# Queries projected by columns, split once, and laid out on the partitions by small transfers

**Profile.** One profiled execution on the slowest core, in us unless ns is written; L12 is line 12 of the kernel. 1 busy time (PEld: TensorE's weight loads), 2 busy tenths in 40 slices (PEclk: granted clock), 3 DMA queues, 4 the chain that ended last, 5 costly groups with the idle time before them and its releaser, 6 DMA issues.

```text
span 412.3 us, 5344 instructions; the slowest of 8 cores (409.5 to 412.3 us)
## 1 busy us (share of the span) xinstructions
PE 394.5 (96%) x2007; PEld 333.2 (81%) x2007; DVE 280.3 (68%) x469; ACT 196.4 (48%) x298; POOL 59.6 (14%) x109
## 2 busy tenths in 40 slices
PE   1999999999999999999999999999999989998994
PEld 1999987888887888888888888888888779797783
DVE  1887977999999729837224162267468989988342
ACT  4857946717664563274044341022044986964120
POOL 0030203602011200300021010200110131322000
PEclk9999999999999999999999999999999999999998
DMA  7999944556798695100484402000110420692011
GB/s 182 309 285 325 349 133 147 209 147 179 273 284 252 243 299 186 53 0 0 105 303 156 172 7 103 6 19 2 51 52 3 163 91 0 205 295 95 21 51 51
DMA packets 18113, 59.85 MB, mean 145 GB/s; under 512 B 1948, under 2 KB 2600, under 8 KB 17960
## 3 DMA queue, kind: packets, MB, share of 16 engines
q1 hardware_dynamic: 17368, 58.21, 43.5%
q10 hardware_dynamic: 720, 1.30, 1.3%
HBM read 55.31 MB, written 4.20 MB: 144 GB/s over the span
## 4 chain that ended last, share of the span: by engine, by line
PE 82%; DVE 5%; issue 5%; ACT 4%; DMA 3%; POOL 1%; SPq 0%; DVEq 0%; POOLq 0%; ACTq 0%
PE banks L1695 54%; PE banks L1798 16%; PE banks L1724 4%; PE banks L1910 3%; PE banks L1768 3%; DVE scores L1311 2%; DMA conv_back<-conv_spill 2%; DMA own_all<-own_first 2%; PE banks L1930 1%; ACT scores L958 1%; DVE probs L1341 1%; DVE late_lo L1139 1%; ACT probs_t L968 1%; ACT late_hi L996 0%; POOL o_rstd L1103 0%
## 5 line engine op out<-in xcount | busy, mean ns | idle before, releaser
L1695 PE MATMUL banks<-kv_hi,x_parts 128*128 128x512 f32 x320 | 99.0, 390 | 0.0
L1695 PEld LDWEIGHTS banks<-kv_hi,x_parts 128*128 128x128 f32 x320 | 59.7, 188 | 12.2
L1695 PE MATMUL banks<-kv_lo,x_parts 128*128 128x512 f32 x160 | 62.3, 389 | 0.0
L1798 PE MATMUL banks<-x_parts,kv_hi 128*128 128x512 f32 x192 | 59.5, 391 | 0.0
L1220 DVE SCALAR_TENSOR_TENSOR conv_out<-conv_in,small,conv_out 128x256 f32<-128x256 f32 x120 | 49.0, 478 | 0.0
L1139 DVE TENSOR_TENSOR w_lo<-w_raw,w_hi 128x1024 fp32r<-128x1024 f32 x36 | 43.2, 1220 | 7.3 <-ACT w_hi L729 7.2
L729 ACT CAST w_hi<-w_raw 128x1024 fp32r<-128x1024 f32 x35 | 36.3, 1049 | 19.7 <-DMA w_raw<-w_early 19.4
L1798 PEld LDWEIGHTS banks<-x_parts,kv_hi 128*128 128x128 f32 x192 | 35.7, 188 | 7.5
L1695 PE MATMUL banks<-w_hi,own_hi 128*128 128x512 f32 x96 | 38.1, 397 | 0.0
L1695 PE MATMUL banks<-w_lo,own_hi 128*128 128x512 f32 x96 | 37.8, 394 | 0.0
L1695 PE MATMUL banks<-w_hi,own_lo 128*128 128x512 f32 x96 | 37.8, 394 | 0.0
(11 more groups left out here) (180 smaller groups left out, 715.6 us busy)
## 6 DMA issues: line engine op xcount, KB each, us to landing
w_raw<-w_early SPq DMA_DIRECT2D x35, 512.0 KB, 5.8
x_raw<-x_cols SPq DMA_DIRECT2D x16, 512.0 KB, 4.8
late_raw<-w_late SPq DMA_DIRECT2D x12, 512.0 KB, 4.8
kv_raw<-w_early SPq DMA_DIRECT2D x8, 512.0 KB, 15.0
rows_early<-x_rows SPq DMA_DIRECT2D x8, 512.0 KB, 6.1
rows_late<-x_rows SPq DMA_DIRECT2D x8, 512.0 KB, 6.2
b_raw<-w_early SPq DMA_DIRECT2D x4, 512.0 KB, 16.4
gate_spill<-gate_piece SPq DMA_DIRECT2D x4, 512.0 KB, 5.5
```

The costliest lines, as they stand in the source:

```text
L1695: done = nc.tensor.matmul(out, a, w, start=first and part == 0, stop=last and part == 2)
L1798: done = nc.tensor.matmul(out.rearrange("p (a b n) -> p a b n", a=2, b=2), w[:, k, cols], x, start=k == 0 and part == 0, stop=k == KD - 1 ...
```

**Old kernel.**

| what | value |
|---|---|
| time, median of 3 | 413.55 us |
| the profiled execution's own time | 414.09 us |
| its span, slowest core (all cores) | 412.3 us (409.5 to 412.3) |
| TensorE matmuls busy | 394.5 us, 96% |
| VectorE, ScalarE, GpSimd busy | 280.3, 196.4, 59.6 us |
| granted TensorE clock of the cores | 0.996 to 0.998 |
| from 313 to 336 us: PE, DVE, ACT busy | 21.98, 20.83, 18.03 us |
| from 336 to 362 us: PE, DVE, ACT busy | 25.06, 24.07, 19.24 us |

**Task.**

```python
h = rmsnorm(x, norm_pre_g[l])                     # x: 2048 x 1024
proj = h @ w_in[l]
u_c, z_c, q, k, v, z_a, g = split_cols(proj)      # q: 512 columns
q = q.reshape(B, S, N_HEADS, 2, HEAD_DIM)         # 4 heads, 2 maps, 64
...
sc = jnp.einsum('bqhmd,bshmd->bhmqs', qi, k).astype(jnp.float32) * scale
bias = -slopes[:, None, None, None] * dist[None, None]
sc = jnp.where(allowed[None, None, None], sc + bias[None], -jnp.inf)
p = jax.nn.softmax(sc, axis=-1)
p = p[:, :, 0] - lam * p[:, :, 1]
return jnp.einsum('bhqs,bshv->bqhv', p.astype(v.dtype), v)
```

**Change tried.** The queries are projected with channels on the partitions, as the z projection is (`own_channels`), four heads of 2 x 128 tokens. ScalarE scales each head out of its bank, VectorE multiplies by the tokens' norms, and once, well ahead of the attention, in the place of token tiles that are used up by then, ScalarE rounds all of them to `q_hi` and VectorE subtracts to `q_lo`. Eight transfers of 64 partitions x 512 bytes per step copy the parts to `q_parts`, twice on the partitions, one or two steps ahead of their use; they are issued by SyncE's queue between the loads of the late weights. The transposes, the copies on GpSimd and the splits of each step go. `masks` moves to the last part of `values`, and the load of `post_g` waits for the last of the transfers.

```diff
@@ -142,7 +142,7 @@
     def values_of(g):
         return [("v", t) for t in range(GROUP * g, GROUP * (g + 1))]
 
-    jobs = [("zc", c) for c in range(CT)] + tokens(0) + own("q")
+    jobs = [("zc", c) for c in range(CT)] + tokens(0) + [("q", c) for c in range(CT)]
     jobs += tokens(1) + own("za") + own("g0") + own("g1") + own("g2") + own("g3")
     jobs += tokens(2) + [("r_t", 1)] + tokens(3) + own("conv_t") + by_columns(1, (0, 1)) + own("conv_back") + by_columns(1, (2, 3))
     jobs += [("yc", i, half) for i in range(OWN) for half in range(2)] + values_of(1)
@@ -151,15 +151,13 @@
 
 
 def last_jobs():
-    jobs = [("v", SEAM - 2), ("q_t", 0), ("q_t", 1), ("v", SEAM - 1)]
+    jobs = [("v", SEAM - 2), ("v", SEAM - 1)]
     for s in range(2):
-        jobs += scores_of(s) + [("q_t", s + 2), ("v", SEAM + s)]
+        jobs += scores_of(s) + [("v", SEAM + s)]
     for s in range(2, STEPS):
         mine = scores_of(s)
         turns = [("p_t", s - 2, g) for g in range(key_blocks(s - 2))]
         jobs += mine[:FRONT[s]] + turns[:TURNED] + mine[FRONT[s]:] + turns[TURNED:]
-        if s + 2 < STEPS:
-            jobs.append(("q_t", s + 2))
         jobs.append(("pv", s - 2))
 
     last = STEPS - 1
@@ -296,7 +294,7 @@
     out_rstd = fixed("out_rstd", [P, OWN])
     place[0] = (place[0] + 63) // 64 * 64
     q_raw_at = place[0]
-    q_raw = fixed("q_raw", [P, OWN, D_CONV])
+    q_raw = fixed("q_raw", [P, N_HEADS, OWN * P])
     attn_gate = fixed("attn_gate", [P, OWN, D_CONV])
     k_rows = fixed("k_rows", [P, 2, BANK])
 
@@ -317,8 +315,10 @@
     distance = mem.at("distance", distance_at, [P, SEQ])
     q_parts_at = rx + 8 * KB
     q_parts = mem.at("q_parts", q_parts_at, [P, 2, MAPS, 2, P], F32R)
-    masks = mem.at("masks", rx + 12 * KB, [P, BANK])
-    q_twice = mem.at("q_twice", rx + 14 * KB, [P, 2, MAPS, 2, HEAD_DIM])
+
+
+    q_hi = mem.at("q_hi", rx + 12 * KB, [P, N_HEADS, OWN * P], F32R)
+    q_lo = mem.at("q_lo", q_raw_at, [P, N_HEADS, OWN * P], F32R)
     r0 = r1 + 96 * KB
     assert mem.base + r0 + 64 * KB <= nc.sbuf_usable_end, (mem.base + r0 + 64 * KB, nc.sbuf_usable_end)
 
@@ -326,6 +326,7 @@
     keys = mem.at("keys", r1, [P, N_HEADS, MAPS, SEQ], F32R)
     values_at = r1 + 64 * KB
     values = mem.at("values", values_at, [P, TILES, D_CONV])
+    masks = mem.at("masks", values_at + 28 * KB, [P, BANK])
     kv_hi = [mem.at(f"kv_hi{n}", r0 + 32 * KB * n, [P, KD, BANK], F32R) for n in range(2)]
     kv_lo = [mem.at(f"kv_lo{n}", r0 + 32 * KB * n + 16 * KB, [P, KD, BANK], F32R) for n in range(2)]
     kv_raw = [mem.at(f"kv_raw{n}", r0 + 32 * KB * n + 16 * KB, [P, KD, BANK]) for n in range(2)]
@@ -499,6 +501,9 @@
 
     def group_columns(g):
         return slice(GROUP * P * g, GROUP * P * (g + 1))
+
+    def spread_turn(s):
+        return 16 * 4 * MAPS * (s // 2 + 1)
 
     def own_cols(i):
         return slice(i * SEG + PAD, (i + 1) * SEG)
@@ -671,10 +676,35 @@
                 sp.wait_ge(probs_ready, map_parts(STEPS - 2))
             sp.dma_start(late_raw[n][:, :], dram["w_late"][n, :, :]).then_inc(late_loaded[n], 16)
 
-        for n in range(6):
-            load_late(n)
-
-        sp.wait_ge(q_doubled, STEPS)
+        def spread_query(s):
+
+            if s >= 2:
+
+                wait_filled(sp, ("s", s - 2, *pieces(s - 2)[-1]))
+            i, h = step_tile(s), step_head(s)
+            for part, q in enumerate((q_hi, q_lo)):
+                for m in range(MAPS):
+                    rows = q[m * HEAD_DIM:(m + 1) * HEAD_DIM, h, i * P:(i + 1) * P].bitcast(F32)
+                    for r in range(2):
+                        sp.dma_start(q_parts[r * HEAD_DIM:(r + 1) * HEAD_DIM, s % 2, m, part, :].bitcast(F32), rows)\
+                            .then_inc(q_spread[s % 2], 16)
+
+        sp.wait_ge(q_lo_ready, 1)
+        spread_query(0)
+        spread_query(1)
+        load_late(0)
+        load_late(1)
+        spread_query(2)
+        spread_query(3)
+        load_late(2)
+        load_late(3)
+        spread_query(4)
+        load_late(4)
+        load_late(5)
+        for s in range(5, STEPS):
+            spread_query(s)
+        for s in range(STEPS - 2, STEPS):
+            sp.wait_ge(q_spread[s % 2], spread_turn(s))
         sp.dma_start(post_g[:, :], dram["norm_post"].to_broadcast((P, D_MODEL))).then_inc(post_g_loaded, 16)
 
         for n in range(6, LATE_CHUNKS):
@@ -804,9 +834,18 @@
         def turn_norms(g):
 
             wait_filled(act, ("r_t", g))
-            if g >= 2:
+            if g == 1:
+
+                act.wait_ge(q_scaled, N_HEADS)
+            else:
                 act.wait_ge(rstd_stored, 16 * (g - 1))
             nc.scalar.copy(rstd_turned[0:GROUP, :], bank(("r_t", g))[0:GROUP, 0:P]).then_inc(drains(("r_t", g)), 1)
+
+        def split_query():
+
+            act.wait_ge(q_scaled, N_HEADS)
+            wait_filled(act, ("v", 11))
+            nc.scalar.copy(q_hi[:, :, :], q_raw[:, :, :]).then_inc(q_hi_ready, 1)
 
 
         act.dma_start(own_first, dram["own_first"]).then_inc(first_own_loaded, 16)
@@ -863,8 +902,10 @@
         split_x(2)
         measure(2)
         split_w(Z_ATTN, (0, 1))
-        for i in range(OWN):
-            project_out(("q", i), i, q_raw[:, i, :], ACT.Copy)
+        for h in range(N_HEADS):
+            wait_filled(act, ("q", h))
+            nc.scalar.activation(q_raw[:, h, :], bank(("q", h))[:, 0:OWN * P], ACT.Copy, scale=Q_SCALE / slope(h))\
+                .then_inc(drains(("q", h)), 1)
 
         split_w(Z_ATTN, (2, 3))
         scale_keys(1)
@@ -939,16 +980,9 @@
         split_x(12)
         split_x(13)
         turn_norms(3)
+        split_query()
         for h in range(N_HEADS):
             split_columns(3, h)
-
-        def split_query(s):
-            if s >= 2:
-
-                wait_filled(act, ("s", s - 2, *pieces(s - 2)[-1]))
-            wait_filled(act, ("q_t", s))
-            turned = bank(("q_t", s))[:, 0:MAPS * P].rearrange("p (m c) -> p m c", m=MAPS)
-            nc.scalar.copy(q_parts[:, s % 2, :, 0, :], turned).then_inc(q_hi_ready, 1)
 
         def exps(s, maps=range(MAPS)):
             n = key_blocks(s) * BANK
@@ -995,12 +1029,8 @@
             act.wait_ge(late_loaded[n], 16)
             nc.scalar.copy(late_hi[n][:, :], late_raw[n][:, :]).then_inc(late_hi_ready, 1)
 
-        split_query(0)
-        split_query(1)
-        split_query(2)
         split_late(0)
         exps(0)
-        split_query(3)
         for s in range(2, STEPS):
             exps(s - 1, (0,))
             if s not in COPIES_BETWEEN:
@@ -1010,8 +1040,6 @@
             copy_probs(s - 2)
             if s in COPIES_BETWEEN:
                 exps(s - 1, (1,))
-            if s + 2 < STEPS:
-                split_query(s + 2)
             for n in LATE_IN_STEP.get(s, ()):
                 split_late(n)
         measure_out(STEPS - 3)
@@ -1103,25 +1131,7 @@
             nc.gpsimd.tensor_tensor(o_rstd[:, s:s + 1], o_var[:, s:s + 1], minus_half[:, 0:1], ALU.pow)\
                 .then_inc(o_rstd_ready, 1)
 
-        def double_query(s):
-
-            if s >= 2:
-
-                wait_filled(pool, ("q_t", s - 2))
-            i, h = step_tile(s), step_head(s)
-            wait_drained(pool, ("q", i))
-            rows = q_raw[:, i, h * P:(h + 1) * P].rearrange("p (m d) -> p m d", m=MAPS)
-            for m in range(MAPS):
-                done = nc.gpsimd.tensor_scalar(q_twice[:, s % 2, m, :, :],
-                                               rows[:, m, :].unsqueeze(1).broadcast_to([P, 2, HEAD_DIM]),
-                                               Q_SCALE / slope(h), 1.0, ALU.mult, ALU.mult)
-            done.then_inc(q_doubled, 1)
-
-        for s in range(5):
-            double_query(s)
         for s in range(2, STEPS):
-            if s + 3 < STEPS:
-                double_query(s + 3)
             if s >= 3:
                 make_out_rstd(s - 3)
 
@@ -1292,11 +1302,16 @@
                                                keys[high, h, m, group_columns(g)].bitcast(F32), ALU.subtract)
             done.then_inc(kt_lo_ready, 1)
 
-        def split_query(s):
-            job = ("q_t", s)
-            dve.wait_ge(q_hi_ready, s + 1)
-            turned = bank(job)[:, 0:MAPS * P].rearrange("p (m c) -> p m c", m=MAPS)
-            subtract_high(q_parts[:, s % 2, :, 1, :], turned, q_parts[:, s % 2, :, 0, :], drains(job))
+        def scale_query(h):
+
+            wait_drained(dve, ("q", h))
+            cols = rstd_cols[:, :].rearrange("p (i n) -> p i n", i=OWN)[:, :, PAD:SEG]
+            rows = q_raw[:, h, :].rearrange("p (i n) -> p i n", i=OWN)
+            nc.vector.tensor_tensor(rows, rows, cols, ALU.mult).then_inc(q_scaled, 1)
+
+        def split_query():
+            dve.wait_ge(q_hi_ready, 1)
+            subtract_high(q_lo[:, :, :], q_raw[:, :, :], q_hi[:, :, :], q_lo_ready)
 
         def add_distance(s, b, m):
 
@@ -1540,6 +1555,8 @@
         split_w(GATE3, (2, 3))
         conv_taps(27, 29)
         split_w(CONV_OUT, (0, 1))
```

(21 more changed lines are left out.)

**Effect.** Run time went down by 0.68%.

The kernel takes 410.68 us (median of 5 runs, 410.28 to 412.05) against 413.9 us before in the same comparison. The ratio is 0.9932 with a 95% interval of 0.9915 to 0.9948, so the change makes it faster by 0.68% (0.52% to 0.85%), about 2.8 us.

What follows compares the result with a forecast made beforehand. TensorE bounds nearly everywhere (96% busy); from about 313 us VectorE, ScalarE and TensorE hand over to each other. 413.55 + 0.33 - 0.9 - 1.2 = 411.8 us, 411.7 with a ScalarE split gone; range 410.5 to 413.0.

Steps and rivals of the forecast that it cites:

- The loop's term: Attention loop: each of four more steps loses a transpose pair or VectorE's split from the chain, 4 x 0.3 = 1.2 us.
- One or the other: Attention loop: per step, either the transpose pair (0.22 us) or the split on VectorE (0.33 us) leaves the chain.
- The four pairs ahead of the loop: Ahead of 313 us, where TensorE alone sets the time: four transpose pairs removed, 4 x 0.22 = 0.9 us saved.
- The projection by columns: Query projection: 96 matmuls of 256 columns in place of 48 of 512, 11.55 against 11.22 us, +0.33 us.
- tight at step 4: Attention loop: ten issues end at 322 to 324 us, landing follows; scores started at 326.81, a small delay is absorbed.
- The way to a slower kernel: Query transfers: issues of 0.61 us, last landing 4.8 us, TensorE stalls, kernel ends at 414.5 us; slower had chance 0.06.
- the stall in step 4: Attention loop, slower case: last small transfer lands at 328.7 us, TensorE stalls 2.3 us, plus 0.5 us more.
- The new work in one piece: New scaling and splits fall where VectorE and ScalarE waited for TensorE for some us; no term in the sum.

**Why the prediction was right, and which term was too small.**

The prediction was 411.7 us with a range of 410.5 to 413.0; measured were 410.68 us. The direction and the mechanism held, the size of the gain did not. The prediction's terms sum to +0.33 - 0.9 - 1.2 - 0.1 = -1.87 us; the stages measured on TensorE's timeline sum to -2.96 us. Of the 1.09 us between them the attention loop has 0.56, the part behind it 0.32, the query projection 0.14 and the pairs of transposes ahead of the loop 0.12, less 0.05 us of scatter. All four miss to the same side, and that the result still lies 0.2 us inside the range's lower edge is in part luck.

- **Main cause: work left the attention loop, above all VectorE's subtraction.** The attention runs in eight steps, 0 to 7. From the first scores of step 2 to the last block of scores of step 7 (the loop) it took 40.63 us before and 38.77 us after. With one 128x256 subtraction per step put back on VectorE in four steps, and nothing else, it took 40.12 us: 1.35 us of the 1.86 us. The rounding copy put back alone on ScalarE gave +0.31 us, the pairs of transposes put back alone on TensorE +0.26 us, all three with their waits +1.74 us. The reverse, the kernel before without its subtraction alone, was not tried. As the three parts sum to 1.92 us and not to 1.74, their shares are good to about 0.2 us.
- **The loop's term was the one too small.** The prediction gave each of four steps either the pair of transposes or the split on VectorE, 0.3 us, 1.2 us in all, and 0.1 us for ScalarE. Measured: 1.86 us. "One or the other" was wrong, "one and most of the rest" was right, and the gain is not spread evenly either. The table has the loop step by step, median of eight cores in us; the last four columns are the changed kernel with the named work put back in four steps:

| from the first scores of step | before | after | all three | subtraction | copy | transposes |
|---|---|---|---|---|---|---|
| 2 to those of step 3 | 6.60 | 6.39 | 6.60 | 6.39 | 6.39 | 6.60 |
| 3 to 4 | 7.22 | 7.11 | 7.21 | 7.22 | 7.11 | 7.01 |
| 4 to 5 | 8.84 | 7.80 | 8.73 | 8.18 | 8.10 | 8.02 |
| 5 to 6 | 8.19 | 7.65 | 8.21 | 8.16 | 7.65 | 7.65 |
| 6 to 7 | 6.49 | 6.65 | 6.49 | 6.98 | 6.65 | 6.48 |
| 7 to its last block | 3.28 | 3.18 | 3.28 | 3.19 | 3.18 | 3.27 |

More than half of the gain, 1.04 us, lies between the scores of steps 4 and 5. There each of the three operations costs something alone: 0.38, 0.30 and 0.22 us. The chain of waits before shows two of them in a row there, the pair of transposes and then the copy on ScalarE (start us, us, what):

```profile
325.05 0.23 PE banks L1768 x2
...
325.36 0.37 ACT q_parts L951
325.73 1.89 ACT late_hi L996 x2
327.62 1.92 ACT scores L958 x2
```

Between the scores of steps 5 and 6 only the subtraction costs, and between those of steps 2 and 3 only the transposes. From 6 to 7 the changed kernel is the slower one by 0.16 us.

- **The busy share doesn't name the engine, not even in the loop alone.** The windows view of the changed kernel's loop (length, then busy us and count of PE, PEld, DVE, ACT and POOL, granted clock, DMA share, GB/s):

```profile
314.07:352.81 38.74, 37.76 (x249) 32.05 (x247) 36.51 (x65) 28.66 (x46) 5.30 (x12) 1.00 0.39 122
```

TensorE is busy for 97% of it, VectorE for 94%, ScalarE for 74%. Yet 4 x 0.33 us of work put back on VectorE cost 1.35 us, and 4 x 0.21 us put back on TensorE cost 0.26 us.

- **The four pairs ahead of the loop: 0.9 us forecast, 1.02 us measured** (0.49 for the first two pairs, 0.27 and 0.26 for the others). There TensorE runs without a gap and a pair costs its 0.22 us and a few hundredths more.
- **The projection by columns: +0.33 us forecast, +0.19 us measured** (11.53 to 11.72 us). Both prices came from other projections: the old form from that of z_a (11.22 us), the new form from that of z (11.55 us). The old form lost 0.3 us in its middle, on seven of the eight cores, where two matmuls follow each other after 0.45 and 0.33 us in place of 0.23 (TensorE's timeline before):

```profile
68.51 0.40 PE L1695 MATMUL banks<-w_lo,own_hi 128*128 128x512 f32 x1
68.96 0.50 PE L1695 MATMUL banks<-w_hi,own_hi 128*128 128x512 f32 x1
69.29 0.39 PE L1695 MATMUL banks<-w_hi,own_lo 128*128 128x512 f32 x1
```

On the eighth core it took 11.20 us, as priced. The new form shows two smaller such places, at its start and in its middle, of 0.08 us each. So the small cost owes something to that pause before, whose reason the trace does not name.

- **The transfers of the queries were foreseen to be tight at step 4, and to cost nothing.** They cost nothing: with no transfers at all from step 2 on the loop took 38.76 us, the same. Step 4 had 1.3 to 1.6 us to spare on the eight cores, and step 5 was tighter, with 0.5 to 1.7 us. The way to a slower kernel asked for 0.61 us an issue, which nearly came (0.58 by the median), and a landing of 4.8 us, which did not (1.9 by the median, the slowest on the slowest core 3.8). Its price for the stall in step 4, 2.3 us, is also 0.4 us more than its own two times give (328.7 less 326.81). With the same bytes in twice as many transfers the loop took 58.1 us and the kernel 430.31 us: the room is small, and it is counted in issues.
- **The new work in one piece was hidden, as forecast.** The copy of 1.05 us on ScalarE and the subtraction of 1.23 us on VectorE stand where VectorE then still waited 2.99 us for TensorE, and the stages around them kept their length within 0.03 us.
- **Open:** the part behind the last scores was 0.32 us shorter by the median (52.26 to 51.94 us). It took 51.9 to 53.0 us on the cores before and 51.9 to 52.0 us after, and up to 52.5 us on single cores of the experiments (53.3 us with twice as many transfers). Whether the change has a part in it (the load of the last gain vector now comes later) was not tried. Nor is the 0.12 us of the loop explained that did not come back with the three operations.

The Trainium skill, "DMA: Bandwidth & Descriptors", section "Anatomy of one DMA — SWDGE (gpsimd) path", says that DMA engines don't wait on semaphores: a wait is made by the issuing sequencer ahead of the transfer. This case's queue behaves so: while the issues of one step run on, all that stands behind them in its order, weight loads included, comes later (the pair of weight loads behind step 4's transfers is issued 18.9 us behind the first scores of step 2 with doubled issues, 11.9 us without). The same section puts the fixed cost of a DMA that GpSimd issues at about 2 us, most of it the wait for the write's receipt. Here the transfers are issued by SyncE, and 32 KB landed in 1.9 us and 16 KB in 1.8 us from the start of the issue, which is close; no run here shows how that time divides.

**What to carry to other kernels.**

Ask of each operation in a loop which engine it keeps from its next hand-over, and measure it: put the operation alone back (or take it alone out) and read the length of the loop. Busy shares would not have told it here. Four operations put back displaced what followed them by 0.33 us each on VectorE, 0.31 us on ScalarE and 0.21 us on TensorE, and the loop paid 0.34, 0.08 and 0.07 us for each. Work that doesn't depend on the step can be done once, ahead of the loop, where the engine waits anyway, and be handed over by transfers, if their issues, counted one by one, end early enough. When whole-kernel times scatter by more than the effect, compare the length of the stage on every core: here it repeated within 0.04 us where the times of one kernel scattered by 1.8 us.

**What the runs showed of the hardware that was not expected.**

Small on-chip transfers of 64 partitions x 512 bytes cost the queue 0.58 us an issue, the same as those of 64 partitions x 256 bytes (median 581 ns in both), so halving them halves nothing. The two loads of 512 KB that stand together took 0.81 us for both (1.04 us in the run with doubled issues).

A pause of TensorE can cost more than its length. In the run with doubled issues the first scores behind a wait of 4.75 us took 3.24 us in place of 2.09. The windows view of that stretch, its columns being the stretch, its length, the busy time (and count) of PE, PEld, DVE, ACT and POOL, the granted clock, the DMA share and GB/s, shows the clock falling:

```profile
312.00:331.00 19.00, 13.42 (x82) 11.16 (x80) 15.27 (x27) 11.94 (x17) 1.90 (x5) 1.00 0.28 80
331.00:336.00 5.00, 3.69 (x12) 2.96 (x13) 1.54 (x3) 0.00 (x0) 0.57 (x2) 0.69 0.61 167
336.00:345.00 9.00, 5.55 (x47) 5.11 (x45) 5.28 (x9) 6.50 (x11) 1.40 (x3) 0.98 0.23 61
```

From 331 to 336 us the mean granted clock is 0.69, and from 333 to 336 us it is 0.50, the lower of the two levels (1.2 GHz in place of 2.4), behind TensorE's idle time of 4.75 us. Behind the pauses of 2.13 and 3.08 us on this core the eight and four matmuls of scores took 2.07 and 1.18 us, as in the changed kernel (2.07 and 1.17).

The length of the pause alone does not decide it. In the same run cores 4 and 0 had the same pause ahead of step 3, behind the same work:

```profile
320.15 3.66 PE L1921 MATMUL banks<-keys,q_parts 128*128 128x512 f32 x8 [2.57 <-issue]
321.00 2.08 PE L1921 MATMUL banks<-keys,q_parts 128*128 128x512 f32 x8 [2.57 <-issue]
```

On core 4 the mean granted clock from 319 to 325 us is 0.72, on core 0 from 320 to 326 us it is 1.00. What made the difference is open.
